# Projection turns of an encoder layer: order of latents, MLA low parts and stores in the queues

### What is the reference?

```python
u = _layer_norm(x) * (1 + sc1) + sh1
h = u @ w_in
q_a, k_a, v_a, q_lat, kv_lat, k_rope = jnp.split(h, offs, axis=-1)
q_a = _apply_rope(_rms_norm(q_a.reshape(B, S, GQA_HEADS, GQA_HEAD_DIM), gqa_q_norm), *rope_a)
k_a = _apply_rope(_rms_norm(k_a.reshape(B, S, GQA_KV_HEADS, GQA_HEAD_DIM), gqa_k_norm), *rope_a)
...
q_m = (_rms_norm(q_lat, mla_q_norm) @ w_uq).reshape(B, S, MLA_HEADS, MLA_NOPE_DIM + MLA_ROPE_DIM)
kv = (_rms_norm(kv_lat, mla_kv_norm) @ w_ukv).reshape(B, S, MLA_HEADS, MLA_NOPE_DIM + MLA_V_DIM)
...
x = _layer_norm(alpha * x + g1 * mix, ln1_g, ln1_b)
...
return _layer_norm(alpha * x + g2 * f, ln2_g, ln2_b)
```

### Which lines change?

Within a turn four queues get another order; the instructions, tiles, buffers and waits are the same. ScalarE copies the latents out of their bank after the eight modulating copies of the turn and ahead of the root of the norms, rather than after the first h copy. VectorE splits them after the sums of squares and ahead of the low part of u, rather than after the moments. GpSimd forms the MLA low parts ahead of the low parts of the values. SyncE issues the grouped and the MLA stores ahead of the store of the GQA values.

```diff
 (SyncE)
         for n in TURNS:
             if n + 3 < NT:
                 load_x(n + 3)
-            if n >= 2:
-                store_va(n - 2)
             if n >= 4:
                 store_grouped(n - 4)
             if n >= 5:
                 store_mla(n - 5)
+            if n >= 2:
+                store_va(n - 2)
             if n >= 4:
                 store_vm(n - 4)
         store_grouped(A - 1)
 (ScalarE)
                     mm.then_inc(t_free, 1)
+            if b >= 0:
+                take_latents(b)
             if n >= 2:
                 root(n - 2)
             if n < NT:
 ...
                 h_copy(a, 0)
             if 2 <= n < NT - 2:
                 root_x(n + 2)
-            if b >= 0:
-                take_latents(b)
             if 0 <= a < NT:
                 h_copy(a, 1)
 (GpSimd)
             if n >= 2:
                 squares(n - 2)
+            if n >= 5:
+                mla_low(n - 5)
+            if n >= 2:
                 va_low(n - 2)
             if n >= 4:
                 vm_low(n - 4)
-            if n >= 5:
-                mla_low(n - 5)
         squares(B)
 (VectorE)
             if n >= 2:
                 sums(n - 2)
+            if n >= 3:
+                split_latents(n - 3)
             if n < NT:
                 dve.wait_ge(u_hi, n + 1)
                 dve.tensor_tensor(u[1][:, n % 2, :, :], uf[:, :, :], u[0][:, n % 2, :, :], ALU.subtract).then_inc(u_ready, 1)
 ...
             if n + 2 < NT:
                 moments(n + 2)
-            if n >= 3:
-                split_latents(n - 3)
             if n >= 2:
                 norms(n - 2)
```

### What did one profiled run look like?

The page is one execution under the profiler, slowest core; times in us unless marked ns, Lnnn a source line. Parts: engine busy times, 40 slices in busy tenths (PEclk is TensorE's granted clock), DMA queues, the critical chain, the costliest instruction groups (busy, mean ns, idle before and its releaser), DMA issues.

```text
span 1744.5 us, 24148 instructions
## 1 busy us (share of the span) xinstructions
PE 1620.7 (93%) x8925; PEld 1384.8 (79%) x8925; DVE 1169.8 (67%) x1579; ACT 844.9 (48%) x1443; POOL 536.4 (31%) x541
## 2 busy tenths in 40 slices
PE   4898974999999999988978999999999999999998
PEld 2898863666657777767767999999999999788886
DVE  3888885877877787658886445544454446555698
ACT  3566653666757676765535333333333334544330
POOL 1133333210113121001333555555655564031000
PEclk8999997999999999999988999999999999999999
DMA  9234467564636363154343455344543457855752
GB/s 364 78 106 121 116 171 211 167 170 135 186 77 153 88 152 88 42 151 145 120 169 107 136 157 157 115 125 147 157 145 123 134 158 258 307 172 175 236 188 96
DMA packets 175909, 266.37 MB, mean 153 GB/s; under 512 B 20760, under 2 KB 118552, under 8 KB 172208
## 3 DMA queue, kind: packets, MB, share of 16 engines
q1 hardware_dynamic: 153436, 172.31, 31.1%
q0 software_dynamic: 20016, 75.71, 15.0%
q10 hardware_dynamic: 2340, 16.80, 3.1%
HBM read 177.42 MB, written 86.87 MB: 152 GB/s over the span
## 4 chain that ended last, share of the span: by engine, by line
PE 70%; DVE 15%; ACT 6%; issue 4%; DMA 3%; SPq 2%; POOL 1%; ACTq 0%; DVEq 0%; POOLq 0%
PE pair L239 19%; PE pair L240 19%; PE pair L241 19%; PE pair L1394 3%; PE pair L1339 2%; PE pair L1340 2%; PE pair L1341 2%; PE pair L1336 1%; PE pair L1337 1%; DMA w_ada_first<-in_w_ada 1%; DVE max_col L1534 1%; SPq L499 1%; ACT p_f L1470 1%; PE pair L1421 1%; ACT p_hi L1474 1%
## 5 line engine op out<-in xcount | busy, mean ns | idle before, releaser
L239 PE MATMUL pair<-x_s_hi,gate_up_hi 128*128 128x384 f32 (+1 forms) x704 | 217.7, 309 | 4.5 <-issue 4.5
L241 PE MATMUL pair<-x_s_hi,gate_up_lo 128*128 128x384 f32 (+1 forms) x704 | 217.7, 309 | 0.0
L240 PE MATMUL pair<-x_s_lo,gate_up_hi 128*128 128x384 f32 (+1 forms) x704 | 217.7, 309 | 0.0
L1470 ACT ACTIVATE p_f<-pair 128x1024 f32<-128x1024 f32 (+1 forms) x144 | 140.6, 977 | 136.7 <-PE pair L1337 65.6
L1526 DVE TENSOR_TENSOR p_lo<-p_f,p_hi 128x1024 fp32r<-128x1024 f32 (+1 forms) x144 | 167.1, 1161 | 42.6 <-ACT p_hi L1474 42.2
L1534 DVE TENSOR_REDUCE max_col<-pair 128x1 f32<-128x1024 f32 x128 | 155.6, 1220 | 51.2 <-PE pair L1394 51.2
L239 PE MATMUL pair<-down_hi,hidden_hi 128*128 128x512 f32 x385 | 150.8, 392 | 3.2 <-ACT sum_f L2682 2.1
L2058 DVE TENSOR_TENSOR gate_up_lo<-gate_up_raw,gate_up_hi 128x512 fp32r<-128x512 f32 x86 | 98.0, 1142 | 82.2 <-ACT gate_up_hi L2050 82.1
L240 PE MATMUL pair<-down_lo,hidden_hi 128*128 128x512 f32 x385 | 150.5, 391 | 0.0
L241 PE MATMUL pair<-down_hi,hidden_lo 128*128 128x512 f32 x385 | 150.3, 390 | 0.0
L1474 ACT ACTIVATE p_hi<-p_f 128x1024 fp32r<-128x1024 f32 (+1 forms) x144 | 145.8, 1012 | 4.6
(11 more groups left out here) (326 smaller groups left out, 4107.9 us busy)
## 6 DMA issues: line engine op xcount, KB each, us to landing
w_ada_late<-in_w_ada ACTq DMA_DIRECT2D x16, 1024.0 KB, 5.2
hidden_f<-hidden_sums_rows SPq DMA_DIRECT2D x44, 320.0 KB, 3.1
hidden_rows<-hidden_a SPq DMA_DIRECT2D x39, 320.0 KB, 2.5
gate_up_raw<-in_w_gate SPq DMA_DIRECT2D x44, 256.0 KB, 3.7
gate_up_raw<-in_w_up SPq DMA_DIRECT2D x44, 256.0 KB, 4.2
down_blocks<-in_w_down SPq DMA_DIRECT2D x44, 256.0 KB, 4.4
down_sums_rows<-down_blocks POOLq DMA_DIRECT2D x22, 512.0 KB, 3.9
down_f<-down_sums_rows SPq DMA_DIRECT2D x44, 256.0 KB, 3.4
```

What stands on the lines that cost most here:

```text
L239: pe.matmul(out, a[0], b[0], start=start, stop=False, skip_group_check=onto)
L240: pe.matmul(out, a[0], b[1], start=False, stop=False, skip_group_check=onto)
L241: return pe.matmul(out, a[1], b[0], start=False, stop=stop, skip_group_check=onto)
L1470: act.activation(pf[:, c % PS, 0:w], src, ACT.Exp, scale=scale).then_inc(e_done, 1)
```

### How long did it take before?

| | |
|---|---|
| median of 3 runs | 1743.24 us (1743.01 to 1745.3) |
| the profiled execution: time, span | 1746.42 us, 1744.5 us |
| TensorE matmul | 1620.7 us, 93% of the span |
| VectorE | 1169.8 us, 67% |
| ScalarE | 844.9 us, 48% |
| GpSimd | 536.4 us, 31% |
| chain that ended last | PE 70%, DVE 15%, ACT 6%, issue 4%, DMA 3%, SPq 2% |

### Faster or slower?

The edit saved 0.77% of the run time.

The kernel takes 1730.74 us (1729.23 to 1732.18, four runs) against 1743.91 us before: a ratio of 0.9923, interval 0.9911 to 0.9935, or 13.2 us less.

A forecast was written before the change was run, and what follows sets the result against it. The prediction took TensorE to set the projection turns after the change: 1.5 to 2.4 us off each of five full turns, about 10 us, and some 1 us in turns with fewer parts, giving 1732 us, between 1726 and 1740.

The forecast's parts named there:

- VectorE's waits for u and for the latents: In the projection turns, VectorE loses 1.3 us a turn waiting for u's high part and about 1.1 for the latents.
- TensorE's wait for the MLA queries: In the projection turns, 4.3 us in three turns; earlier MLA low parts and stores should take most of it away.
- its way to the slower side: ScalarE, blocked on latents' transposes, delays root and u about a microsecond a turn; ends near 1748 us; slower: chance 0.04.
- So TensorE sets the turn.: In the projection turns, VectorE gives up about 2.4 us a turn and more, leaving TensorE to set the length.
- TensorE's idle time: In the projection turns, TensorE idles some 2.8 us, as the chain of waits runs mostly through VectorE.
- The contention: GpSimd's low parts stretch VectorE's 3.8 us split; moved ahead it runs quicker, but some contention returns on the norms.
- The turns with fewer parts: Projection turns that lack some parts of the full turns, expected to give some 1 us.
- The five turns with more parts: The five full projection turns, each expected 1.5 to 2.4 us shorter, about 10 us.

### Why was the prediction right, and where it was not?

The forecast was 1732 us, by shorter turns of the projections; 1730.7 us was measured. The main cause: the projections run in turns, each of which takes every step of the stage for another tile; VectorE's queue sets the length of a turn, and it waits less in it. In the seven turns 3 to 9 VectorE's waits, nearly all of them for ScalarE's copy of the latents and for the high part of u, fell from 17.1 to 3.2 us; its busy time went from 128.1 to 128.8 us, and the seven turns are shorter by 13.1 us, against 13.2 us for the kernel. The waits stay away because SyncE's stores were put in another order too: otherwise ScalarE is held up by the stores of the tile before and comes late to the latents.

VectorE's queue in turns 3 to 9, in us. The gaps are the short times between operations in which no wait is shown; busy time holds what GpSimd stretches:

| kernel | length | busy | waits | gaps | kernel time |
|---|---|---|---|---|---|
| before | 151.9 | 128.1 | 17.1 | 6.7 | 1743.9 |
| after | 138.8 | 128.8 | 3.2 | 6.8 | 1730.7 |
| latents early, the rest as before | 151.3 | 131.7 | 12.7 | 6.9 | 1746.6 |
| GpSimd and SyncE changed, latents as before | 146.0 | 122.8 | 16.3 | 6.9 | 1740.4 |
| whole change, GpSimd put back | 145.8 | 133.2 | 5.9 | 6.7 | 1739.4 |
| whole change, SyncE put back | 167.7 | 125.8 | 35.7 | 6.3 | 1768.8 |
| whole change, fewer matmuls | 138.7 | 128.7 | 3.2 | 6.8 | 1731.6 |
| the same, GpSimd writing zeros | 126.4 | 115.9 | 3.6 | 6.8 | 1712.9 |

- **The waits taken away.** The prediction put VectorE's waits for u and for the latents at 2.4 us a turn; over the seven turns they were 16.3 us, 2.3 a turn, and 3.2 us are left. It took TensorE's wait for the MLA queries as a further term and expected most of it to go; it fell only from 4.3 to 3.0 us in three turns, and no turn's length hangs on it. And it took the parts as separate terms that add up, which they are not. The early latents alone shortened turns 3 and 4, which have no MLA stores, from 19.85 to 18.06 us, and lengthened turns 5 to 7 from 22.80 to 23.82: no gain in all, ratio 1.0007 (0.9997 to 1.0016). The low parts and stores alone gave 0.27%, together they gave 0.77%.
- **The moves one by one.** SyncE's order takes away waits: with it put back the kernel took 1768.8 us, 1.48% slower than before. The store of the values, first in the queue, waited for a low part now formed after the MLA low parts, ScalarE waited up to 6.1 us for the grouped stores behind it, and VectorE up to 7.6 us for the latents. GpSimd's order mostly lowers what its subtractions cost VectorE: with it put back the kernel took 1739.4 us, and of the 7.0 us by which the seven turns grew, 4.4 us were VectorE's busy time and 2.7 us its waits. The prediction had no such terms; its way to the slower side looked at the root and u only. ScalarE's and VectorE's moves were only tried together.
- **"So TensorE sets the turn."** This step was wrong. With 24 of the projection's matmuls left out of each turn, some 4.2 us of TensorE, the kernel took 1731.6 us and turns 5 to 7 stayed at 21.04 us (20.98 before that). VectorE sets them: 19.6 us of busy time, 0.5 us of waiting, and 1 us of gaps between some 37 operations. The prediction had set TensorE's 19.9 us against VectorE's 18.8 us of turn 8, in which VectorE has no mean and variance of a further tile to take any more; in turns 5 to 7 it was busy 19.7 us. That the size came out all the same is in part luck: TensorE's idle time, 2.8 us a turn, was about as large as VectorE's waits.
- **The contention.** The prediction expected some of what GpSimd costs VectorE to come back on the norms. All of it came back: in turn 7 the split of the latents fell from 3.2 to 0.9 us, the first operation of the grouped norms rose from 0.8 to 3.9 us, and VectorE's busy time was 19.85 us after 19.70 us before. That this is in the turn's length is shown with GpSimd's MLA subtractions replaced by zeros, on top of the left-out matmuls: VectorE's busy time in the seven turns fell by 12.8 us, the turns by 12.3 us. The Trainium skill, "SBUF — State Buffer", section "Who interferes with whom", says that a VectorE instruction with two inputs in SBUF contends with a GpSimd instruction that reads SBUF, and not with one that only writes. The traces agree: the two-input norm of the query latent took 3.63 us beside a subtraction and 0.48 us beside zeros. Here one operation with a single input stretched too, the cast that begins the split: 1.20 us beside GpSimd in turn 8 before, 0.35 us after.
- **The term that was mis-sized.** The turns with fewer parts were put at 1 us together; turns 3 and 4 alone gave 3.8 us (2.05 and 1.72), and turn 10 gave 0.7 us back. VectorE's two waits are in turns 3 and 4 in full (1.3 and 0.7 us a turn before). The five turns with more parts, put at about 10 us, gave 9.3.

What stays open is how much of the 18.7 us that the zeros gave comes from their reading nothing, and how much from their ending sooner.

### What carries over to other kernels?

Add up an engine's queue over a stage, as busy time, waits and gaps, and take work from one engine at a time to see which of them the stage follows: here it was VectorE, though TensorE was busier. In a pipeline of in-order queues a wait named in the profile can be held by a second loop. Moving one step early is then worth nothing, or worse than nothing, until the steps that free its buffers move too: so test each part of a reordering alone, and look at which wait has grown. Put the store whose buffer is needed first at the front of the store queue, and behind it the ones that wait for late results: here one late store held all behind it. And where no engine seems full, count VectorE's stretched instructions as its work, not as slack: taking 4.2 us a turn from the engine that was busiest by the profile did nothing here.

### What did the runs show of the hardware?

After the change, in turn 7, one VectorE operation with two inputs, 0.82 us alone, took 3.90 us: it began at 162.28 us, while three back-to-back GpSimd operations ran from 162.17 to 165.50 (spans on GpSimd are rough), and ended after the last of them. It lost against all three and not only against the one already running. The Trainium skill, "SBUF — State Buffer", section "Summary: rules for kernel authors", says that of a VectorE operation with two SBUF inputs and a GpSimd operation that reads SBUF the second one to issue blocks until the first finishes. The trace agrees that VectorE blocks, but in turn 7 the GpSimd instructions that followed went first as well.

This was not so in every turn. In turn 6 the same operation waited for one GpSimd instruction only, and the next one, 1.25 us in turn 7, took 1.83 us behind it:

```profile
141.41 1.34 POOL L868 TENSOR_TENSOR vm_lo<-kv_mla,vm_hi 128x512 fp32r<-128x512 f32 x1
141.52 1.92 DVE L998 TENSOR_TENSOR qk<-h,norm_factors 128x640 f32<-128x640 f32 x1
142.72 1.83 POOL L855 TENSOR_TENSOR squares<-h 128x640 f32<-128x640 f32 x1
```

In turn 8 it took 3.12 us behind two. What decides between one, two and three is not shown.
